# RG-LRU and pooling trunk on eight cores: row sums for tile 1's norm, roots first on ScalarE, weight casts in pieces

## The chip, the cores and the metric

The kernel runs on the 8 cores of one Trainium2 chip. Each core works on its own 2 of the 16 sequences, with no exchange between cores. The metric is device time in microseconds of the slowest core. TensorE, VectorE, ScalarE and GpSimd (PE, DVE, ACT and POOL in the profile) each work through their own list of instructions in order and wait on semaphores; SyncE (SP) only issues transfers, and GpSimd issues the transfers that cast float32 to bfloat16.

## The reference

For x of 2 x 2048 rows and 1024 columns per core:

- h = RMSNorm(x) * norm_g, and z = h @ W_in with 5120 columns: x_lru (1024), gate_lru (1024), x_pool (512), gate_pool (512), and two merge logits (1024 each).
- y_lru: causal depthwise convolution of x_lru over 4 positions, two block-diagonal 128 x 128 gates r and i, a = exp(-8 r softplus(-lambda)), u = sqrt(1 - a*a) * i * x, the scan h = a*h + u over time, times silu(gate_lru).
- y_pool: causal means over 2, 4, 8 and 16 positions minus x_pool, a 128 x 128 linear map per group, a scale, times silu(gate_pool).
- m = sigmoid(merge_lru) * (y_lru @ P_lru) + sigmoid(merge_pool) * (y_pool @ P_pool), x1 = x + m @ W_out, x2 = x1 + sigmoid(RMSNorm(x1) @ W_pg) * (p @ W_pe), and the output is RMSNorm(x2).

## The kernel before

**Phase 1** holds the time axis in the free dimension. There are 8 tiles of 512 positions (tile j is sequence j % 2), and each tile has 8 steps, one for each 128 columns of x_lru: 64 steps q, and 11 more to drain. In step q TensorE issues, each as 8 matmuls of 128x512 unless said otherwise: `xa` of step q (L580), the two gates `r` and `i` of step q-1 from `xcb` (L615, L617, one each), the LRU gate of step q-3, the merge logits `ma` and `mb` and the projections `pl` (8) and `pp` (4) of step n = q-11, and half of the pool inputs. So steps 0 to 10 hold some 27 matmuls, later ones 54 or 55. Every matmul of step q that reads `xcb` waits for ScalarE's last piece of step q-1.

Per step ScalarE copies the bank of `xa` to `xs` (L754) and `bx` (L757), takes the tanh of the gates, the exponential and square of `a` (L772 to L790), and at its end casts the convolved `bx` to `xcb` (L813). In odd steps it takes two roots (L764) right after `xs` and `bx`; the root lies in another function table than tanh, so a table load stands before and behind. VectorE adds three convolution taps into `bx` (L878), makes the scan's input (L884), scans (L977) and does the products. GpSimd keeps the halos, adds the pooling windows, clamps the argument of the root and issues the casting loads.

**Norm of a tile.** The projections read `hT`, which VectorE makes in 8 instructions from the transposed input, `norm_g` and 1/rms (L867). For tiles 2 to 7, ScalarE squares the rows of the tile with a running sum, four times 128x1024 (L708, `xin` and `xalt`), GpSimd takes the power -1/2 (L438, L441), and the result is broadcast through DRAM. SyncE loads one block of rows per step, one step ahead of its use. For tile 0 the squares of the transposed chunks are summed by VectorE (L907, L911) and one float32 matmul with `ones` sums over partitions (L586). For tile 1, whose transposed chunks `x1` lie in the still unused half of `w_m`, ScalarE squares 8 chunks of 128x512 at the end of steps 1 to 4 (L819), GpSimd adds them (L542, L546), the matmul with `ones` stands in step 5 (L607), and ScalarE makes 1/rms from it with a logarithm and an exponential (L716, L718). The tile's 8 norms stand in steps 6 and 7, four in each.

**Weights.** All weights come as float32. `w_f` and `w_m` are cast once into SBUF. The projection blocks (`wp`, a ring of three, one block per step, 768 KB in float32) are read and cast again from DRAM for n = 0 to 15 (steps 9 to 24, issued by GpSimd, L429, L430). In steps 19 to 22 GpSimd issues casts of all 8 blocks from DRAM to DRAM (`scr_wp`, L433, L434, 1.5 MB of float32 per step); from n = 16 on SyncE loads the blocks from there (L318). The weights of phase 2 are cast from DRAM to DRAM in one transfer each: `w_out` in step 26 (4 MB of float32), `w_ple_proj` in step 28 (1 MB), `w_ple_gate` in step 30 (4 MB).

**Phase 2** runs 32 tiles of 128 rows (L665, L679 and others), and is not touched by the change.

## Time and profile before

| | us |
|---|---|
| median of 3 runs | 1145.96 (1137.38 to 1146.27) |
| the profiled execution | 1143.69 |
| its span, slowest core (3) | 1142.2 |
| its fastest core (0) | 1114.5 |
| TensorE busy, core 3 | 1053.8 (92%) |
| VectorE, ScalarE, GpSimd busy | 885.0, 704.0, 401.0 |
| bytes read from, written to HBM | 135.57 MB, 33.04 MB |

The page and all views show core 3 unless another is named, and times count from its first instruction. A row of waits says which instruction waited for which, how long in all, how many times, and the longest. A stretch of the windows view gives the busy time of each engine with the number of its instructions in brackets; a busy TensorE can still run at half clock, so the number of its matmuls says more than its busy time. Some per cent of the matmul records can be missing.

### The profile page before, as it was taken

To read this page: it belongs to the slowest core of one execution; us is meant where nothing else is said; L and a number is where in the kernel's file an instruction comes from. 1 tells how busy PE (TensorE), PEld (TensorE's weight loads), DVE (VectorE), ACT (ScalarE), POOL (GpSimd) and SP (SyncE) were. 2 spreads that over 40 slices of the span, in tenths; PEclk is the share of its full clock that TensorE was granted. 3 is DMA by queue.
4 is the path that set the end of the run, shared out by engine and by line. 5 is a ranking of instruction groups with operands and counts; after the bars stand their busy time and mean duration, and the time that the engine had idled before them with its cause. 6 is when DMAs were issued, how large, how long until landed. Compare 5 with 4: busy or idle time off the path is not lost.

```text
span 1142.2 us, 19177 instructions; the slowest of 8 cores (1114.5 to 1142.2 us)
## 1 busy us (share of the span) xinstructions
PE 1053.8 (92%) x4900; PEld 474.7 (42%) x4900; DVE 885.0 (77%) x1171; ACT 704.0 (62%) x1129; POOL 401.0 (35%) x671
## 2 busy tenths in 40 slices
PE   3767899998899899999999999999999999999993
PEld 0223344443344334444444444444444444444441
DVE  4789989778779688997898898878425777777774
ACT  3877876656677476767776676766213555555553
POOL 3655644434433233342342242232002333333331
PEclk9978889998999989999999999999999999999997
DMA  8944874298377921432331221111662555555541
GB/s 147 194 106 96 111 171 110 47 136 148 85 95 170 167 60 47 127 115 66 111 113 55 65 84 38 57 38 56 201 232 88 164 163 177 164 161 166 174 135 75
DMA packets 68987, 134.61 MB, mean 118 GB/s; under 512 B 7552, under 2 KB 31232, under 8 KB 68480
## 3 DMA queue, kind: packets, MB, share of 16 engines
q1 hardware_dynamic: 49232, 104.35, 28.9%
q0 software_dynamic: 17776, 27.40, 17.7%
q10 hardware_dynamic: 1872, 1.62, 0.8%
q8 instruction: 43, 0.70, 0.3%
q14 instruction: 64, 0.52, 0.2%
HBM read 135.57 MB, written 33.04 MB: 148 GB/s over the span
## 4 chain that ended last, share of the span: by engine, by line
PE 56%; DVE 14%; issue 10%; DMA 9%; ACT 7%; POOL 3%; DVEq 1%; ACTq 0%; POOLq 0%; SPq 0%
PE ps L580 49%; DMA xin<-x 4%; DVE th L1035 3%; DVE xr L1026 3%; ACT junk L849 3%; DVE xr L1038 2%; PE qs L665 2%; DMA xT<-xT 2%; POOL stat L438 2%; DVE bx L878 2%; POOL stat L441 1%; PE qs L679 1%; DMA wp<-scr_wp 1%; DMA w_m_sb<-xT 1%; PE ps L615 1%
## 5 line engine op out<-in xcount | busy, mean ns | idle before, releaser
L580 PE MATMUL ps<-hT,w_f_sb 128*128 128x512 bf16 x1528 | 379.6, 395 | 14.0 <-ACT ba L772 9.5
L580 PEld LDWEIGHTS ps<-hT,w_f_sb 128*128 128x128 bf16 x1528 | 154.2, 101 | 209.8 <-issue 47.0
L580 PE MATMUL ps<-hT,w_m_sb 128*128 128x512 bf16 x1024 | 233.2, 381 | 0.0
L878 DVE SCALAR_TENSOR_TENSOR bx<-xs,cst,bx 128x512 f32<-128x512 f32 x192 | 186.8, 973 | 52.4 <-ACT bx L757 41.0
L580 PEld LDWEIGHTS ps<-hT,w_m_sb 128*128 128x128 bf16 x1024 | 100.7, 98 | 122.7 <-issue 6.4
L526 POOL TENSOR_SCALAR be<-be 128x512 f32<-128x512 f32 x64 | 63.2, 988 | 193.4 <-ACT be L790 192.2
L580 PE MATMUL ps<-x,wp 128*128 128x512 bf16 x512 | 121.8, 381 | 2.3 <-DMA wp<-scr_wp 2.3
L679 PE MATMUL qs<-w_pg_sb,x1nT 128*128 128x512 bf16 x512 | 120.9, 379 | 2.6 <-ACT x1nT L837 2.6
L665 PE MATMUL qs<-w_out_sb,mI 128*128 128x512 bf16 x512 | 115.5, 379 | 0.1
L754 ACT ACTIVATE xs<-ps 128x512 f32<-128x512 f32 x64 | 38.0, 594 | 105.9 <-PE ps L580 99.6
L438 POOL TENSOR_SCALAR stat<-stat 128x1 f32<-128x1 f32 (+1 forms) x70 | 37.5, 536 | 170.9 <-ACT x1n L842 137.6
L977 DVE TENSOR_TENSOR_SCAN be<-ba,carry,bx 128x512 f32<-128x512 f32 x64 | 87.4, 1366 | 8.0 <-DVE bx L884 8.0
L926 DVE SCALAR_TENSOR_TENSOR tha<-tha,ps 128x512 f32<-128x512 f32 x64 | 43.7, 683 | 64.0 <-PE ps L580 64.0
L830 ACT ACTIVATE th<-qs 128x512 f32<-128x512 f32 x64 | 38.1, 596 | 85.1 <-PE qs L679 85.1
L500 POOL COPY halo_a<-xs 128x3 f32<-128x3 f32 x64 | 19.0, 296 | 165.2 <-ACT xs L754 165.2
L580 PEld LDWEIGHTS ps<-x,wp 128*128 128x128 bf16 x512 | 50.2, 98 | 63.6 <-issue 5.5
L679 PEld LDWEIGHTS qs<-w_pg_sb,x1nT 128*128 128x128 bf16 x512 | 50.0, 98 | 62.9 <-issue 2.9
L580 PE MATMUL ps<-yb,wp 128*128 128x512 bf16 x256 | 66.9, 384 | 4.8 <-ACT bx L757 4.8
L665 PEld LDWEIGHTS qs<-w_out_sb,mI 128*128 128x128 bf16 x512 | 48.6, 98 | 53.9 <-issue 0.6
L1044 DVE SCALAR_TENSOR_TENSOR x1n<-xr,stat,g2b 128x1024 bf16<-128x1024 f32 x32 | 41.1, 1285 | 31.4 <-POOL stat L441 31.4
L1051 DVE SCALAR_TENSOR_TENSOR xr<-xr,stat,fg 128x1024 f32<-128x1024 f32 x32 | 41.1, 1285 | 30.4 <-POOL stat L441 30.4
L795 ACT ACTIVATE tha<-ps 128x512 f32<-128x512 f32 x64 | 38.7, 605 | 37.7 <-PE ps L580 30.1
(111 smaller groups left out, 1703.5 us busy)
## 6 DMA issues: line engine op xcount, KB each, us to landing
wp<-scr_wp SPq DMA_DIRECT2D x48, 384.0 KB, 3.8
xr<-x SPq DMA_DIRECT2D x32, 512.0 KB, 4.0
y<-xr SPq DMA_DIRECT2D x32, 512.0 KB, 2.6
xT<-xT SPq DMA_DIRECT2D x48, 256.0 KB, 5.1
xin<-x SPq DMA_DIRECT2D x22, 512.0 KB, 5.8
m_scr<-mT SPq DMA_DIRECT2D x64, 128.0 KB, 2.0
mI<-m_scr SPq DMA_DIRECT2D x16, 512.0 KB, 5.1
w_f_sb<-w_in POOLq DMA_DIRECT2D x24, 256.0 KB, 14.7
```

The costliest lines, as they stand in the source:

```text
L438: e.tensor_scalar(out=dst, in0=src, scalar1=1.0 / D, scalar2=EPS, op0=ALU.mult, op1=ALU.add).then_inc(p_sem, 1)
L526: e.tensor_scalar(out=be[r % 3][:], in0=be[r % 3][:], scalar1=1.0, scalar2=0.0, op0=ALU.min, op1=ALU.max).then_inc(p_cl, 1)
L580: ins = e.matmul(bank[:], lhsT=w[:, k, :], rhs=src[:, k, :], start=(k == 0), stop=(k == nk - 1))
L665: ins = e.matmul(bank[:], lhsT=mI[j % 3][:, k, (t % 2) * U:(t % 2) * U + U], rhs=w_out[:, k, h * 512:(h + 1) * 512], start=(k == 0), stop= ...
L679: ins = e.matmul(bank[:], lhsT=x1nT[b][:, k, :], rhs=w_pg[:, k, h * 512:(h + 1) * 512], start=(k == 0), stop=(k == 7))
L795: e.activation(out=tha[:], in_=bank[:], func=AF.Tanh, scale=0.5).then_inc(a_tm, 1)
L830: e.activation(out=th[h][:], in_=bank[:], func=AF.Tanh, scale=0.5).then_inc(a_th, 1)
L878: e.scalar_tensor_tensor(out=y[:], in0=xs[q % 2][:, i:i + T], scalar=col(CW + i * 8 + q % 8), in1=y[:], op0=ALU.mult, op1=ALU.add).then_in ...
L926: e.scalar_tensor_tensor(out=tha[:], in0=tha[:], scalar=1.0, in1=bank[:], op0=ALU.add, op1=ALU.mult).then_inc(v_ma, 1)
L977: e.tensor_tensor_scan(out=be[p % 3][:], data0=ba[p % 3][:], data1=bx[p % 4][:], initial=carry[:, seq, sp:sp + 1], op0=ALU.mult, op1=ALU.a ...
L1044: e.scalar_tensor_tensor(out=x1n[t % 3][:], in0=xr[t % 5][:], scalar=stat2[:, 1, t:t + 1], in1=g2b[:], op0=ALU.mult, op1=ALU.mult).then_in ...
L1051: e.scalar_tensor_tensor(out=xr[i % 5][:], in0=xr[i % 5][:], scalar=stat2[:, 3, i:i + 1], in1=fg[:], op0=ALU.mult, op1=ALU.mult).then_inc( ...
```

## The change

- **Tile 1.** The squares of 8 transposed chunks and GpSimd's 7 additions go. SyncE loads the 512 rows of tile 1 (2 MB) in steps 0 and 1, ScalarE squares them with running sums at the end of steps 1, 2 and 3 (1, 1 and 2 blocks), GpSimd takes the power in step 4, VectorE multiplies the identity by each block's 1/rms (four times 128x128), and the matmul with `ones` then gives 1/rms in every partition; ScalarE only copies it. The `x1` chunks are loaded two per step in steps 1 to 4. The norms stand in steps 5, 6 and 7 (2, 3 and 3).
- **ScalarE.** The two roots of an odd step stand ahead of `xs` and `bx`. A small exponential on a constant comes first in the program, and the work on `lru_lambda` moves behind the 1/rms of tile 0.
- **VectorE.** The three taps stand in a row, then the norms, then the scan's input. At the start the sums of tile 0 stand ahead of the constants.
- **Weights.** The projection blocks are cast for n = 0 to 7 only and stored from SBUF to `scr_wp` by SyncE (384 KB in steps 11 to 18); from n = 8 on SyncE loads them from there. `w_out`, `w_ple_gate` and `w_ple_proj` are cast in 8, 8 and 1 pieces (16 of 512 KB and one of 1 MB in float32), one in each even step from 20 to 52.

ScalarE in steps 4 and 5, from the square of `a` to the start of the next tanh; `hT<-w_m_sb` are squares of `x1` chunks, `xin` is a block of rows of tile 2, `be` are the roots. Before:

```order
L790 ACTIVATE be<-ba 128x512
L803 ACTIVATE xbs<-ps 128x512
L813 ACTIVATE xcb<-bx 128x512
L819 ACTIVATE hT<-w_m_sb 128x512 x2
L708 ACTIVATE xin,stat<-xin 128x1024
L754 ACTIVATE xs<-ps 128x512
L757 ACTIVATE bx<-ps,cst 128x512
L716 ACTIVATE rbc<-ps,cst 128x512
L718 ACTIVATE rbc<-rbc 128x512
L764 ACTIVATE be<-be 128x512 x2
L772 ACTIVATE ba<-ps,cst 128x512
```

The same place on ScalarE after the change:

```order
L810 ACTIVATE be<-ba 128x512
L823 ACTIVATE xbs<-ps 128x512
L833 ACTIVATE xcb<-bx 128x512
L718 ACTIVATE xin,stat<-xin 128x1024
L768 ACTIVATE be<-be 128x512 x2
L775 ACTIVATE xs<-ps 128x512
L778 ACTIVATE bx<-ps,cst 128x512
L783 ACTIVATE rbc<-ps 128x512
L790 ACTIVATE ba<-ps,cst 128x512
```

The squares are gone from here, the roots have moved ahead of `xs`, and logarithm and exponential have become one copy.

GpSimd in steps 18 and 19, from one step's carry to the next one's halos. Before:

```order
L550 COPY carry<-be 128x1
L429 DMA wp<-w_proj_lru 128x1024
L430 DMA wp<-w_proj_pool 128x512
L433 DMA scr_wp<-w_proj_lru 256x1024
L434 DMA scr_wp<-w_proj_pool 256x512
L500 COPY halo_a<-xs 128x3
L448 COPY xs<-halo_a 128x3
```

GpSimd after the change, from step 19's halos through step 20:

```order
L517 COPY halo_a<-xs 128x3
L473 COPY xs<-halo_a 128x3
L534 TENSOR_TENSOR pb<-xbs 128x526
L537 TENSOR_TENSOR pb<-pb 128x524
L547 TENSOR_SCALAR be<-be 128x512
L561 COPY carry<-be 128x1
L517 COPY halo_a<-xs 128x3
L473 COPY xs<-halo_a 128x3
L455 DMA scr_wout<-w_out 128x1024
L547 TENSOR_SCALAR be<-be 128x512
```

Step 19 issues no transfer any more, and step 20 one piece of `w_out`.

SyncE's transfers from the start up to step 9. Before, and then after the change:

```order
L340 DMA x0<-xT 128x512 x8
L302 DMA w_m_sb<-xT 128x512 x8
L299 DMA xin<-x 128x1024
L299 DMA xT3<-x 128x1024
L299 DMA xin<-x 128x1024
L299 DMA xT3<-x 128x1024
L311 DMA xT3<-xT 128x512 x3
```

```order
L354 DMA x0<-xT 128x512 x8
L307 DMA xin<-x 128x1024
L307 DMA xT3<-x 128x1024
L307 DMA hT2<-x 128x2x1024
L310 DMA w_m_sb<-xT 128x512 x8
L301 DMA xin<-x 128x1024
L301 DMA xT3<-x 128x1024
L301 DMA xin<-x 128x1024
L301 DMA xT3<-x 128x1024
L319 DMA xT3<-xT 128x512 x3
```

The rows of tile 1 (the first three behind `x0`) now go ahead of the `x1` chunks and of the rows of tile 2.

The diff, cut to its core:

```diff
@@ norms
-        return [(1, k) for k in {6: (0, 1, 2, 3), 7: (4, 5, 6, 7)}.get(s, ())]
+        return [(1, k) for k in {5: (0, 1), 6: (2, 3, 4), 7: (5, 6, 7)}.get(s, ())]
@@ sync
-                    if q < 4:
+                    if q < 6:
                         e.wait_ge(a_xs, q + 1)
-                        load_x1(2 * q)
-                        load_x1(2 * q + 1)
-                    if q in (4, 5):
-                        e.wait_ge(a_xs, q + 1)
-                        load_rows(q - 4)
-                    if q in (6, 7):
+                    if q == 0:
+                        load_rows1(0, 1, xin[:], d_xin)
+                        load_rows1(1, 1, xalt, d_xalt)
+                    if q == 1:
+                        load_rows1(2, 2, x23, d_x23)
+                    if q in (1, 2, 3, 4):
+                        load_x1(2 * q - 2)
+                        load_x1(2 * q - 1)
+                    if 4 <= q < 8:
                         load_rows(q - 4)
...
-                    if 16 <= n + 2 < NQ:
+                    if 0 <= n < 8:
+                        store_wp(n)
+                    if 8 <= n + 2 < NQ:
                         load_wp(n + 2)
@@ gpsimd
+                def cast_weights(i):
+                    if i < 8:
+                        e.dma_start(out=scr_wout[:, i], in_=w_out_d[:, i]).then_inc(d_scrw, 16)
+                    elif i < 16:
+                        e.dma_start(out=scr_wpg[:, i - 8], in_=w_pg_d[:, i - 8]).then_inc(d_scrw, 16)
+                    else:
+                        e.dma_start(out=scr_wpe, in_=w_pe_d).then_inc(d_scrw, 16)
...
-                    if 9 <= q < 25:
-                        load_wp(q - 9)
...
-                    if 19 <= q < 23:
-                        cast_proj(q - 19)
-                    if q == 26:
-                        e.dma_start(out=scr_wout, in_=w_out_d).then_inc(d_scrw, 16)
-                    if q == 28:
-                        e.dma_start(out=scr_wpe, in_=w_pe_d).then_inc(d_scrw, 16)
-                    if q == 30:
-                        e.dma_start(out=scr_wpg, in_=w_pg_d).then_inc(d_scrw, 16)
+                    if q == 4:
+                        rstd(stat1[:, 0, 1, :], stat1[:, 1, 1, :], a_s1, 4, p_s1, 0, 4)
...
+                    if 9 <= q < 17:
+                        load_wp(q - 9)
+                    if q >= 20 and q % 2 == 0 and (q - 20) // 2 < 17:
+                        cast_weights((q - 20) // 2)
...
-                    if 1 <= q <= 4:
-                        for k in range(2 * q - 2, 2 * q):
...
-                                e.tensor_tensor(out=sq1[:, 3, :], in0=sq1[:, 3, :], in1=sq1[:, k % 3, :],
-                                                op=ALU.add).then_inc(p_s1, 1)
@@ tensor
-                        e.wait_ge(p_s1, 7)
-                        e.matmul(bank[:], lhsT=ones[:], rhs=sq1[:, 3, :], start=True, stop=True).then_inc(full, 1)
+                        e.wait_ge(v_s0, 11)
+                        e.matmul(bank[:], lhsT=ones[:], rhs=thb[:], start=True, stop=True).then_inc(full, 1)
@@ scalar
-                        spread_rms(1)
-                    if q % 2 == 1 and 3 <= q <= NQ + 1:
...
+                        bank = filled1(e, "rb", 1)
+                        e.wait_ge(v_h, 8)
+                        e.activation(out=rbc[:], in_=bank[:], func=AF.Copy).then_inc(a_rb, 1)
...
+                    for b in {1: (0,), 2: (1,), 3: (2, 3)}.get(q, ()):
+                        square_rows1(b)
@@ vector
-                    if q % 8 == 7 or q == 6:
-                        for c in now:
-                            norm(*c)
-                        now = []
...
+                    if q < NQ:
+                        for i in range(3):
+                            tap(q, i)
+                    for c in now:
+                        norm(*c)
+                    if q == 4:
+                        e.wait_ge(p_s1, 2)
+                        for b in range(4):
+                            e.tensor_scalar(out=thb[:, b * 128:(b + 1) * 128], in0=tha[:, 0:128],
+                                            scalar1=stat1[:, 1, 1, b:b + 1], scalar2=None, op0=ALU.mult).then_inc(v_s0, 1)
+                    if 0 <= p < NQ:
                         input_of_scan(p)
```

## Rows read from the trace of the kernel before

**Rows 1.** Span and granted clock of three of the eight cores.

```profile
core 0: 1114.5 us, clock 0.979
...
core 3: 1142.2 us, clock 0.965
...
core 7: 1138.4 us, clock 0.969
```

**Rows 2.** Windows, core 3: stretch, length, busy us (instructions) of PE, PEld, DVE, ACT, POOL; clock.

```profile
0.00:120.00 120.00, 71.26 (x251) 27.44 (x252) 90.15 (x138) 83.82 (x134) 63.22 (x110) 0.89 0.71 137
120.00:240.00 120.00, 120.00 (x524) 52.90 (x524) 103.69 (x141) 85.27 (x139) 57.60 (x100) 0.94 0.59 108
240.00:320.00 80.00, 69.78 (x295) 29.61 (x294) 57.57 (x76) 47.44 (x78) 30.20 (x50) 0.91 0.69 122
...
360.00:420.00 60.00, 53.46 (x225) 22.80 (x224) 45.50 (x59) 36.76 (x60) 20.94 (x30) 0.89 0.61 129
420.00:780.00 360.00, 360.00 (x1670) 163.18 (x1669) 311.16 (x404) 259.19 (x416) 123.61 (x195) 1.00 0.26 76
```

**Rows 3.** The same view of core 7.

```profile
240.00:320.00 80.00, 68.18 (x282) 28.60 (x281) 54.56 (x70) 45.34 (x73) 29.39 (x47) 0.88 0.63 115
...
360.00:420.00 60.00, 54.25 (x243) 23.87 (x242) 47.46 (x61) 40.53 (x65) 22.21 (x33) 0.97 0.63 132
```

**Rows 4.** The same view of core 0.

```profile
240.00:320.00 80.00, 76.75 (x350) 34.84 (x356) 66.92 (x87) 56.68 (x92) 35.49 (x57) 1.00 0.72 132
```

**Rows 5.** Waits of ScalarE, core 3, 230 to 320: total us, times, longest us.

```profile
ACT xin L708 <- DMA xin<-x: 21.8, 3, 10.8
```

**Rows 6.** The same view of 340 to 420.

```profile
ACT xin L708 <- DMA xin<-x: 15.3, 2, 13.0
```

**Rows 7.** DMA issues in 230 to 320: count, KB each, median us to landing.

```profile
xin<-x SPq DMA_DIRECT2D x4, 512.0 KB, 13.6
```

**Rows 8.** The same view of 340 to 420.

```profile
scr_wpg<-w_ple_gate POOLq DMA_DIRECT2D x1, 2048.0 KB, 20.4
```

**Rows 9.** The same view of 420 to 780.

```profile
xin<-x SPq DMA_DIRECT2D x8, 512.0 KB, 4.5
```

**Rows 10.** Waits of TensorE in the first 120 us: total us, times, longest us.

```profile
PE ps L615 <- ACT xcb L813: 18.7, 8, 4.2
...
PE ps L607 <- POOL hT L546: 5.6, 1, 5.6
```

**Rows 11.** Timeline of the start: start us, us, engine, line, operation.

```profile
12.04 4.67 DVE L911 TENSOR_TENSOR thi<-thi,be 128x512 f32<-128x512 f32 x6
13.88 0.56 POOL L407 DMA_DIRECT2D w_f_sb<-w_in  x1 [10.72 <-DMA x<-xT]
...
16.85 2.05 PE L586 MATMUL ps<-thi,ones 128*128 128x512 f32 x2 [16.85 <-DVE thi L911]
```

**Rows 12.** Timeline of step 5 and of the last norms of tile 1.

```profile
65.21 2.94 POOL L546 TENSOR_TENSOR hT<-hT 128x512 f32<-128x512 f32 x2 [2.98 <-ACT hT L819]
65.39 1.64 DVE L987 SCALAR_TENSOR_TENSOR bx<-thi,bx 128x512 f32<-128x512 f32 x1
...
66.46 0.57 ACT L754 ACTIVATE xs<-ps 128x512 f32<-128x512 f32 x1
...
70.47 1.28 ACT L716 ACT_TABLE_LOAD   x1 [2.77 <-PE ps L607]
...
81.84 0.61 ACT L754 ACTIVATE xs<-ps 128x512 f32<-128x512 f32 x1
...
90.89 0.68 DVE L987 SCALAR_TENSOR_TENSOR bx<-thi,bx 128x512 f32<-128x512 f32 x1
...
92.75 5.82 DVE L867 SCALAR_TENSOR_TENSOR hT<-w_m_sb,cst,rbc 128x512 bf16<-128x512 f32 x4
```

**Rows 13.** Timeline of ScalarE in an odd step of the even stretch.

```profile
631.90 0.60 ACT L754 ACTIVATE xs<-ps 128x512 f32<-128x512 f32 x1 [3.31 <-PE ps L580]
...
634.48 1.15 ACT L764 ACTIVATE be<-be 128x512 f32<-128x512 f32 x2
```

More of the change, by code:

```diff
@@ L313, in load_wp, with store_wp @@
                 def load_wp(n):
-                    if n == 16:
-                        e.wait_ge(d_scrp, 128)
+                    if n < 16:
+                        e.wait_ge(d_scrp, 16 * (n - 7))
                     filled1(e, "pp", n - 3)
                     e.dma_start(out=wp[n % 3][:], in_=scr_wp[n % 8]).then_inc(d_wp[n % 3], 16)
+                def store_wp(n):
+                    e.wait_ge(d_wq[n % 3], 32 * (n // 3 + 1))
+                    if n >= 1:
+                        e.wait_ge(d_scrp, 16 * n)
+                    e.dma_start(out=scr_wp[n], in_=wp[n % 3][:]).then_inc(d_scrp, 16)
                 def store_m(n):
@@ L377, in _ @@
                         e.dma_start(out=g2b[:], in_=g2_d.partition_broadcast(128)).then_inc(d_g2b, 16)
[L378 removed]
+                        e.dma_start(out=w_pe[:], in_=scr_wpe).then_inc(d_wpg, 16)
                     if q == NQ + GLAG + 3:
@@ L729, in _ @@
                     e.activation(out=be[k % 3][:], in_=x0[:, k, :], func=AF.Square).then_inc(a_s0, 1)
-                e.wait_ge(v_zero, 1)
-                spread_rms(0)
+                bank = filled1(e, "rb", 0)
+                e.activation(out=rbc[:], in_=bank[:], func=AF.Ln, scale=1.0 / D, bias=col(EP)).then_inc(a_rb, 1)
+                e.wait_ge(a_rb, 1)
+                e.activation(out=rbc[:], in_=rbc[:], func=AF.Exp, scale=-0.5).then_inc(a_rb, 1)
+                e.wait_ge(d_cst, 16)
+                e.activation(out=cst[:, TMP:TMP + 8], in_=cst[:, LAM:LAM + 8], func=AF.Exp, scale=-1.0).then_inc(a_sp, 1)
+                e.wait_ge(a_sp, 2)
+                e.activation(out=cst[:, TMP:TMP + 8], in_=cst[:, TMP:TMP + 8], func=AF.Ln, bias=1.0).then_inc(a_sp, 1)
                 e.wait_ge(v_cst, 2)
-                e.wait_ge(v_ch, 1)
                 for q in range(LAST):
@@ L748, in _ @@
                         e.dma_start(out=rbc[:], in_=rs_scr[m].rearrange("p b -> (p b)").partition_broadcast(128)).then_inc(d_rb, 16)
+                    if q % 2 == 1 and 3 <= q <= NQ + 1:
+                        for i in (q - 3, q - 2):
+                            e.wait_ge(p_cl, i + 1)
+                            e.activation(out=be[i % 3][:], in_=be[i % 3][:], func=AF.Sqrt, scale=-1.0,
+                                         bias=1.0).then_inc(a_sq, 1)
                     if q < NQ:
@@ L759, in _ @@
                     if q == 5:
-                        spread_rms(1)
-                    if q % 2 == 1 and 3 <= q <= NQ + 1:
-                        for i in (q - 3, q - 2):
-                            e.wait_ge(p_cl, i + 1)
-                            e.activation(out=be[i % 3][:], in_=be[i % 3][:], func=AF.Sqrt, scale=-1.0,
-                                         bias=1.0).then_inc(a_sq, 1)
+                        bank = filled1(e, "rb", 1)
+                        e.wait_ge(v_h, 8)
+                        e.activation(out=rbc[:], in_=bank[:], func=AF.Copy).then_inc(a_rb, 1)
                     r = q - 1
@@ L813, in _ @@
                         e.activation(out=xcb[q % 2][:], in_=bx[q % 4][:], func=AF.Copy).then_inc(a_xcb, 1)
-                    if 1 <= q <= 4:
-                        for k in range(2 * q - 2, 2 * q):
-                            e.wait_ge(d_xc[k], 32)
-                            if k >= 3:
-                                e.wait_ge(p_s1, max(k - 3, 1))
-                            e.activation(out=sq1[:, k % 3, :], in_=x1[:, k, :], func=AF.Square).then_inc(a_s1, 1)
+                    for b in {1: (0,), 2: (1,), 3: (2, 3)}.get(q, ()):
+                        square_rows1(b)
                 e.wait_ge(v_m, NQ)
@@ L911, in _ @@
                     e.tensor_tensor(out=thi[:], in0=thi[:], in1=be[k % 3][:], op=ALU.add).then_inc(v_s0, 1)
+                e.wait_ge(d_cst, 16)
+                e.tensor_scalar(out=cst[:, HBA:HBA + 16], in0=cst[:, BA:BA + 16], scalar1=0.5, scalar2=None,
+                                op0=ALU.mult).then_inc(v_cst, 1)
+                e.tensor_scalar(out=cst[:, HPSC:HPSC + 4], in0=cst[:, PSC:PSC + 4], scalar1=0.5, scalar2=None,
+                                op0=ALU.mult).then_inc(v_cst, 1)
+                e.wait_ge(p_idf, 2)
+                e.tensor_copy(out=ident[:], in_=tha[:, 0:128]).then_inc(v_id, 1)
                 e.wait_ge(a_rb, 2)
```

104 lines of the change are left out of this document (42 added, 62 removed).

## The prediction

> **What bounds the kernel now.** I read the spans of the cores first, then the windows of the slowest, then the waits inside the windows that are not full. The cores differ by 28 us although they do the same work [rows 1], so something outside the instruction lists differs among them. The reader is to see in the windows of core 3 that TensorE is the bound where nothing disturbs it: from 420 to 780 it is busy all the time and issues 1670 matmuls in 360 us, 4.64 per us [rows 2]. I use that rate to turn missing matmuls into time, since it holds both idle time and half clock.
>
> Three stretches fall short of it [rows 2]. From 0 to 120 core 3 records 251 of 557 (120 x 4.64), so 66 us are short; part of that is loading, the rest is the chain through ScalarE and VectorE in steps with only some 27 matmuls. From 240 to 320 it records 295 of 371: 76 / 4.64 = **16.4 us**. From 360 to 420 it is 225 of 278: 53 / 4.64 = **11.4 us**. A fourth, 120 to 240, has a busy TensorE but 524 of 557: 33 / 4.64 = 7.1 us, at a granted clock of 0.94, so part of it ran at the lower level of 1.2 GHz. Core 7 loses (371 - 282) / 4.64 = 19.2 and (278 - 243) / 4.64 = 7.5 us in the two middle stretches [rows 3], core 0 only (371 - 350) / 4.64 = 4.5 us in the first of them [rows 4]. So the spread of the cores is mostly there.
>
> The waits name the cause of the middle stretches: ScalarE stands in its queue at a block of rows that hasn't landed, 21.8 us in 3 waits [rows 5] and 15.3 us in 2 [rows 6], and behind it stand `xs`, the taps, `xcb` and then TensorE. These row loads take 13.6 us to land there [rows 7] against 4.5 in the even stretch [rows 9]. The casts in flight are those of `scr_wp` in the first stretch and of `w_ple_gate` in the second, which takes 20.4 us alone [rows 8].
>
> **The change, part by part, for core 3.**
>
> Casts. The first stretch now carries 1.5 MB of float32 per step for `scr_wp` beside 0.75 MB for the ring; after the change steps 19 to 24 carry no ring casts and half a MB every second step. That is the source traffic cut from 2.25 to 0.25 MB per step. `w_out` and `w_ple_gate` likewise come as 16 pieces instead of two transfers of 4 MB. A piece is an eighth of the 4 MB transfer; an eighth of 20.4 us [rows 8] is 2.6 us, and with it a row load would land in some 4.5 + 2.6 = 7.1 us. ScalarE waits 3.31 us for TensorE before `xs` in an odd step anyway [rows 13], and the load is issued about a step (11.7 us) ahead, so 7.1 us is covered. I take both losses as gone, -16.4 and -11.4. The bounds are nothing gained (0) and all of it.
>
> Steps 11 to 18 gain a store of 384 KB each on SyncE's queue, ahead of the loads of `xT`. The row loads of 512 KB land in 4.5 us [rows 9]; with a store ahead of one it is below 9 us, for blocks used a step later. Nothing, with the same cover; if that were gone, up to 4 us a step.
>
> Here the Trainium skill speaks against the change. The page "DMA: Bandwidth & Descriptors", section "Rules for kernel authors", asks for transfers of at least 1 MiB and for many small ones to be coalesced. By that the 16 pieces would be the worse form; the trace shows no TensorE wait on a cast, only on loads that run beside a long one, so I hold the length of the cast for what costs. What the rule would do here is the second rival.
>
> Tile 1's 1/rms. In step 5 `xs` of the step stands at 66.46 and that of step 6 at 81.84, so 15.4 us [rows 12]. In it ScalarE waits 2.77 us for the matmul with `ones`, loads a table in 1.28 us [rows 12] and makes logarithm and exponential, at about 0.6 each as two roots take 1.15 [rows 13]. That is 5.25 us; the copy gives back 0.6: **-4.65**. TensorE's own wait of 5.6 us before that matmul [rows 10] lies in the same time and isn't counted again. The row squares of tile 1 replace eight chunk squares at like cost in elements (4 x 1024 for 8 x 512): 0. The four products with the identity are a quarter of a tap each, below 1 us for all, beside ScalarE's long step: 0. The first table comes earlier: the sums of tile 0 end at 16.7 and are a chain of six in 4.67 us that began at 12.04, while the sixth chunk had only just landed at 13.88 [rows 11]. Two more chunks come behind it, so the data allow little: **-0.6** (bounds 0 and -2).
>
> On the table the page "ScalarE: Activation LUTs", section "What ACT_TABLE_LOAD costs", adds a drain to the load and counts 2.66 us for a switch; by it this part would gain 1.4 us more. The trace has the next activation at 70.47 + 1.3 us, so it shows no drain, and I count 1.28.
>
> GpSimd's additions. Seven go. Beside one pair (65.21, 2.94 us) a VectorE product takes 1.64 us, without one 0.68 [rows 12]: almost 1 us lost per VectorE instruction that overlaps. TensorE waits 18.7 us for `xcb` in 8 waits up to 120 [rows 10], and taps lie ahead of `xcb`. The chain also runs through ScalarE's own list, which doesn't get shorter, so I take **-2** (bounds 0 and -7).
>
> Order. In the even stretch the roots fit: 1.28 + 1.15 = 2.43 us in front of `xs`, where ScalarE idles 3.31 [rows 12, 13]. Worth 0, since TensorE is the bound there. With a block of rows ahead (1.25 us) it is 3.7, which would make `xs` 0.4 us late. In step 7 the last norms of tile 1 now end at 92.75 + 5.82 = 98.57 [rows 12], 7.6 us behind that step's `xs`. After the change roots (2.4), `xs` and `bx` (1.3), three taps (2.5 to 4) and three norms (3 to 4.4) precede that point, 9.2 to 12.1 us. TensorE needs them for step 8, so: **+1.5** (bounds 0 and +4). In later tiles the two last norms end 3 to 4 us later than now, in a step of 11.7 us; they still fit. Taps in a row give `xcb` one or two VectorE instructions earlier; 0.
>
> Start: -4.65 - 0.6 - 2 + 1.5 = -5.75. **Sum**: -16.4 - 11.4 - 5.75 = -33.6, so the span of core 3 goes from 1142.2 to 1108.6. The profiled execution took 1143.69, 1.5 more than the span, which gives 1110. It is 2.3 below the median of the runs shown (1145.96). Core 7 would come to 1138.4 - 19.2 - 7.5 - 5.75 = 1105.9 [rows 1], so core 3 stays the slowest. What is late next in the middle stretches is nothing: TensorE is full there.
>
> **Rivals.**
>
> *Rows late at the start* (0.10). SyncE now carries 2 MB more in the steps where the casts of `w_f` land, and the first block of tile 2 stands behind the last `x1` chunks. If it comes 4 to 6 us late at the head of step 5, the gain of the start is lost: 1110 + 5.75 = 1116. For it: the DMA engines are 0.71 busy over the first 120 us, against 0.26 in the even stretch [rows 2]. Against: the weights are issued four steps ahead of use.
>
> *Pieces collide* (0.03, slower). Every piece falls in an even step, where blocks of rows and `xT` chunks are loaded as well. Now four steps of casting cost 16.4 us, 4.1 each [rows 2]. If each of the 17 pieces cost that, it would be 70 us: 1110 + 70 = 1180. It decides from (33.6 + 11.5) / 17 = 2.7 us per piece upward, 11.5 being 1%. Against: a row load stalls where its landing triples, and a piece is an eighth of the transfer that did this. This is what the rule of "DMA: Bandwidth & Descriptors" would make of the pieces.
>
> *Half of the stalls stay* (0.12). They might come from the other cores' traffic rather than from this core's casts, as cores 0 and 3 differ that much [rows 2, 4]. All cores cut their traffic, so at most half of 27.8 stays: 1110 + 14 = 1124.
>
> *The clock gives back more* (0.12). The 7.1 us at lower clock from 120 to 240 follow a start with an idle TensorE; cores without them exist (core 0's mean is 0.979 against 0.965 [rows 1]). With a denser start they vanish: 1103.
>
> *The change does less than it says* (0.02): some other stage is later than now by as much, and the time is the same.
>
> **How the numbers follow.** Forecast 0.61, 1110. From 1097 (clock gained, and GpSimd's additions at -7) to 1124 (half the stalls stay) the range leaves out some 2 in 10. A change of 1%, 11.5 us, is what a measurement can tell. Faster by over 1% are all cases but the pieces, the last rival and the worst tail of the third: 0.93. Same 0.04, slower 0.03.
>
> **What would show it.** Right: windows of 20 us between 240 and 420 with some 93 matmuls on all cores, no ScalarE wait on `xin` above 2 us there, a spread of the cores under 15 us, step 5 of some 11 us, and no table load ahead of the copy to `rbc`. Wrong: a ScalarE wait on a block of rows in steps 1 to 5, TensorE idle at the first matmul of a tile for `hT`, or ScalarE waits on `xin` in every even step from 20 to 52.

## The result, and the profile after

| | before | after |
|---|---|---|
| median of 20 runs, us | 1143.06 | 1137.39 |
| lowest | 1137.38 | 1133.56 |
| ratio, with its 95% interval | | 0.9955 [0.9936, 0.9973] |
| profiled execution | 1143.69 | 1133.56 |
| its slowest core | 3 (1142.2) | 0 (1132.0) |
| spread of the cores | 28 | 11 |

The forecast was 1110, with 1097 to 1124. The measured time is outside: 0.45% faster, 5.7 us where 33.6 were expected. In some executions of every kernel one or more pairs of cores show a lower granted clock and run longer; single times and segments below are from executions and cores without that ("none" where a kernel had no such execution), while some ratios take in executions in which a pair or two had it.

The spans and granted clocks of the cores after, to set beside [rows 1]:

```profile
core 0: 1132.0 us, clock 0.975
...
core 3: 1126.6 us, clock 0.978
...
core 7: 1130.0 us, clock 0.975
```

Core 3 has 15.6 us less than in [rows 1], but core 0 has 17.5 us more and is now the slowest. So the change takes away a loss that only some cores had and adds one that all have. The mean of the eight spans hardly moves, from 1128.1 to 1126.0 us.

Windows of core 3 after, in the columns of [rows 2]:

```profile
0.00:120.00 120.00, 67.27 (x244) 26.42 (x245) 78.11 (x135) 77.26 (x124) 49.86 (x101) 0.87 0.73 148
120.00:240.00 120.00, 112.88 (x513) 50.10 (x512) 107.46 (x142) 89.68 (x144) 52.67 (x91) 0.99 0.66 134
240.00:320.00 80.00, 77.48 (x359) 34.72 (x358) 69.97 (x92) 56.83 (x92) 30.02 (x46) 1.00 0.42 108
...
360.00:420.00 60.00, 59.31 (x275) 26.63 (x273) 54.05 (x72) 42.42 (x70) 21.68 (x36) 1.00 0.38 101
420.00:780.00 360.00, 358.19 (x1659) 162.04 (x1658) 312.47 (x404) 257.40 (x410) 118.16 (x200) 1.00 0.31 83
```

Against [rows 2], at 4.64 matmuls per us, the middle stretches give back (359 - 295) / 4.64 = 13.8 us and (275 - 225) / 4.64 = 10.8 us; the other three lose 1.5, 2.4 and 2.4 us. A window full before (x1670) is no longer full.

Where the start goes is in the waits of core 0 in the first 120 us, total us, times, longest; first those of ScalarE:

```profile
ACT xin L718 <- DMA xin<-x: 12.5, 1, 12.5
ACT be L740 <- DMA x<-xT: 6.3, 4, 2.0
```

and those of TensorE:

```profile
PE ps L626 <- ACT xcb L833: 24.1, 5, 16.2
...
PE ps L591 <- DVE hT L884: 9.1, 1, 9.1
```

One ScalarE wait of 12.5 us is new, and TensorE's longest wait for `xcb` is 16.2 us, against 4.2 in [rows 10]. The timeline of ScalarE at the head of step 5, start and duration in us (`be` are the roots):

```profile
59.81 0.62 ACT L833 ACTIVATE xcb<-bx 128x512 bf16<-128x512 f32 x1
72.90 1.06 ACT L718 ACTIVATE xin<-xin 128x1024 f32<-128x1024 f32 x1 [12.46 <-DMA xin<-x]
73.86 0.19 ACT L718 ACTIVATION_READ_ACCUMULATOR xin<-xin 128x1 f32 x1
74.07 1.28 ACT L768 ACT_TABLE_LOAD   x1
75.36 1.15 ACT L768 ACTIVATE be<-be 128x512 f32<-128x512 f32 x2
76.42 0.58 ACT L775 ACTIVATE xs<-ps 128x512 f32<-128x512 f32 x1
```

The square of tile 2's first block of rows stands ahead of table, roots and `xs`. Nothing in this kernel needs that square before step 9; it merely stands first in the queue. Its load, on SyncE's queue in the same execution:

```profile
55.02 0.82 SPq L310 DMA_DIRECT2D w_m_sb<-xT  x2
55.94 0.54 SPq L301 DMA_DIRECT2D xin<-x  x1
```

It is issued at 55.94 behind the last two chunks of `x1`, and lands some 17 us later. The transfers of core 0 from 26 to 70 us (packets and MB; then the issues with their KB and median us to landing), after:

```profile
DMA packets 4231, 9.06 MB, mean 206 GB/s; under 512 B 454, under 2 KB 454, under 8 KB 4228
w_f_sb<-w_in POOLq DMA_DIRECT2D x11, 256.0 KB, 23.2
w_m_sb<-xT SPq DMA_DIRECT2D x8, 256.0 KB, 16.4
xin<-x SPq DMA_DIRECT2D x2, 512.0 KB, 12.9
```

and before:

```profile
DMA packets 3926, 7.95 MB, mean 181 GB/s; under 512 B 440, under 2 KB 440, under 8 KB 3923
w_f_sb<-w_in POOLq DMA_DIRECT2D x11, 256.0 KB, 12.1
w_m_sb<-xT SPq DMA_DIRECT2D x8, 256.0 KB, 10.6
xin<-x SPq DMA_DIRECT2D x2, 512.0 KB, 5.5
```

Each of these three kinds takes 1.5 to 2.4 times as long to land. The rows of tile 1 (2 MB) now go into a stretch in which the casts of `w_f` already keep the engines busy; that they are what slows the others is the likely reason, but no run adds or takes away these loads alone. The Trainium skill ("DMA: Bandwidth & Descriptors", section "Queues, rings and completion order") says that each DMA engine alternates between the queues it has work for, a packet of each in turn; the trace agrees so far as GpSimd's casts and SyncE's loads both became slower together.

The second loss, in later tiles, is seen in step 31 of core 0, the last of a tile. The timeline:

```profile
379.87 1.06 ACT L718 ACTIVATE xin<-xin 128x1024 f32<-128x1024 f32 x1 [4.84 <-DMA xin<-x]
...
381.04 1.28 ACT L768 ACT_TABLE_LOAD   x1
382.33 1.15 ACT L768 ACTIVATE be<-be 128x512 f32<-128x512 f32 x2
383.39 0.58 ACT L775 ACTIVATE xs<-ps 128x512 f32<-128x512 f32 x1
...
384.75 4.35 DVE L895 SCALAR_TENSOR_TENSOR bx<-xs,cst,bx 128x512 f32<-128x512 f32 x3 [5.12 <-ACT bx L778]
...
389.02 2.77 DVE L884 SCALAR_TENSOR_TENSOR hT<-xT,cst,rbc 128x512 bf16<-128x512 f32 x2
...
392.04 3.56 PE L591 MATMUL ps<-hT,w_f_sb 128*128 128x512 bf16 x8 [3.87 <-DVE hT L884]
```

The reader is to see a chain over three engines: ScalarE waits 4.84 us for a block of rows; table and roots stand between it and `xs`; VectorE idles 5.12 us, and its norms stand behind the taps; TensorE needs those norms for the next tile and idles 3.87 us, in a stretch where it bounds the kernel. The page sums TensorE's waits for these norms over the run, last column the idle time before the group and what ended it:

```profile
L591 PE MATMUL ps<-hT,w_f_sb 128*128 128x512 bf16 x1528 | 369.6, 387 | 14.4 <-DVE hT L884 14.4
```

Not all of it is the loss in later tiles: 9.1 us of the 14.4 are one wait before 120 us, for the norms of tile 1, as the waits above show. From 180 to 780 the same wait is 5.3 us in 4 times on core 0 and 1.8 to 6.8 us over the eight cores.

### The profile page after: what moved, and what is told of

Read it like the earlier page. It is cut to its first block, busy times and chain, and to the rows that moved or that the text cites. A ratio compares the mean times of both kernels' runs of the same rounds, so it can differ in the third digit from the quotient of the medians.

```text
span 1132.0 us, 19199 instructions; the slowest of 8 cores (1120.9 to 1132.0 us)
## 1 busy us (share of the span) xinstructions
PE 1038.2 (92%) x4900; PEld 471.5 (42%) x4900; DVE 883.2 (78%) x1175; ACT 704.6 (62%) x1128; POOL 377.5 (33%) x656
## 3 DMA queue, kind: packets, MB, share of 16 engines
q0 software_dynamic: 15440, 21.11, 13.6%
## 4 chain that ended last, share of the span: by engine, by line
PE 66%; DVE 12%; issue 8%; DMA 7%; ACT 4%; POOL 1%; DVEq 1%; SPq 0%; ACTq 0%; POOLq 0%
PE ps L591 45%; PE qs L676 8%; PE qs L689 7%; DMA xin<-x 5%; DVE bx L895 4%; DVE hT L884 3%; PE qs L696 2%; DMA wp<-scr_wp 1%; PE ps L628 1%; PE tp L705 1%; DVE th L1043 1%; PE ps L626 1%; ACT bx L778 1%; DMA x<-xT 1%; DVE bx L901 1%
## 5 line engine op out<-in xcount | busy, mean ns | idle before, releaser
L591 PE MATMUL ps<-hT,w_f_sb 128*128 128x512 bf16 x1528 | 369.6, 387 | 14.4 <-DVE hT L884 14.4
L895 DVE SCALAR_TENSOR_TENSOR bx<-xs,cst,bx 128x512 f32<-128x512 f32 x192 | 192.8, 1004 | 85.7 <-ACT bx L778 71.1
L591 PEld LDWEIGHTS ps<-hT,w_f_sb 128*128 128x128 bf16 x1528 | 151.7, 100 | 202.5 <-issue 31.1
L775 ACT ACTIVATE xs<-ps 128x512 f32<-128x512 f32 x64 | 37.9, 593 | 94.3 <-PE ps L591 88.4
L985 DVE TENSOR_TENSOR_SCAN be<-ba,carry,bx 128x512 f32<-128x512 f32 x64 | 84.2, 1315 | 14.4 <-DVE bx L901 14.4
L463 POOL TENSOR_SCALAR stat<-stat 128x1 f32<-128x1 f32 (+1 forms) x71 | 36.4, 513 | 173.3 <-ACT x1n L858 139.7
L547 POOL TENSOR_SCALAR be<-be 128x512 f32<-128x512 f32 x64 | 54.6, 853 | 118.9 <-ACT be L810 118.9
L517 POOL COPY halo_a<-xs 128x3 f32<-128x3 f32 x64 | 16.3, 255 | 208.2 <-ACT xs L775 208.1
L591 PE MATMUL ps<-yb,wp 128*128 128x512 bf16 x256 | 65.7, 379 | 0.0
```

Source lines behind the costliest of these rows:

```text
L547: e.tensor_scalar(out=be[r % 3][:], in0=be[r % 3][:], scalar1=1.0, scalar2=0.0, op0=ALU.min, op1=ALU.max).then_inc(p_cl, 1)
L591: ins = e.matmul(bank[:], lhsT=w[:, k, :], rhs=src[:, k, :], start=(k == 0), stop=(k == nk - 1))
L775: e.activation(out=xs[q % 2][:, 3:T + 3], in_=bank[:], func=AF.Copy).then_inc(a_xs, 1)
L895: e.scalar_tensor_tensor(out=y[:], in0=xs[q % 2][:, i:i + T], scalar=col(CW + i * 8 + q % 8), in1=y[:], op0=ALU.mult, op1=ALU.add).then_in ...
L985: e.tensor_tensor_scan(out=be[p % 3][:], data0=ba[p % 3][:], data1=bx[p % 4][:], initial=carry[:, seq, sp:sp + 1], op0=ALU.mult, op1=ALU.a ...
```

## The experiments

I compare kernels by the start of `xs` (ScalarE's first copy of a step) in the timelines of ScalarE. The table gives that start in steps 5, 8, 16 and 63 in us, and the length of eight steps in between. 94.1 us is a stretch in which TensorE is full. "Time" is the lowest of the kernel. Runs whose names begin with a, b and c were made on three chips, on which the kernel before had its lowest run at 1136.4, 1138.8 and 1135.1. The last column, "mean span", is the mean over all cores with a granted clock of 0.965 or more, in all executions of the kernel; the kernel before has 1126.0, 1125.5 and 1127.4 there on the three chips. Single cores spread around it by 3 to 8 us (one standard deviation), so it tells more than the one core whose segments stand beside it.

| kernel (core) | 5 | 8 | 16 | 16-24 | 24-32 | 32-40 | 40-48 | 63 | time | mean span |
|---|---|---|---|---|---|---|---|---|---|---|
| before (3) | 66.5 | 102.8 | 191.7 | 111.1 | 103.7 | 95.9 | 94.1 | 773.1 | | |
| before (0) | 64.8 | 101.1 | 183.3 | 97.7 | 102.6 | 93.8 | 94.1 | 748.1 | | |
| after (3) | 76.8 | 109.9 | 194.6 | 97.4 | 95.5 | 96.2 | 94.7 | 755.2 | | |
| after (0) | 76.4 | 109.3 | 198.5 | 96.3 | 100.9 | 94.1 | 95.2 | 762.2 | 1133.6 | 1128.7 |
| a1_casts_only (3) | 64.5 | 100.9 | 183.6 | 94.3 | 94.1 | 94.1 | 94.1 | 736.7 | 1114.4 | 1109.5 |
| a2_compute_only (3) | 73.0 | 106.1 | 191.4 | 105.6 | 104.7 | 94.2 | 94.1 | 766.6 | 1145.4 | 1137.8 |
| a3_row_late (3) | 64.2 | 98.2 | 183.3 | 97.3 | 96.6 | 96.9 | 96.5 | 747.8 | 1123.3 | 1114.5 |
| a4_norms_first (3) | 73.6 | 104.7 | 193.7 | 94.1 | 94.1 | 94.5 | 94.9 | 747.8 | 1123.4 | 1117.7 |
| b1_late_and_first (3) | 62.3 | 94.4 | 183.1 | 94.1 | 94.5 | 95.4 | 94.9 | 739.8 | 1113.2 | 1107.5 |
| b2_casts_roots (0) | 68.9 | 98.4 | 185.7 | 95.7 | 95.4 | 95.9 | 95.4 | 745.6 | 1115.0 | 1110.2 |
| b3_rows_early (3) | 63.6 | 97.0 | 181.6 | 95.5 | 96.5 | 95.9 | 94.7 | 740.8 | 1123.1 | 1115.6 |
| b4_casts_taps (0) | 65.7 | 105.0 | 190.4 | 94.2 | 94.2 | 94.1 | 94.1 | 743.6 | none | 1110.7 |
| c1_casts_both (0) | 67.8 | 101.8 | 187.4 | 96.9 | 95.0 | 94.8 | 94.6 | 745.7 | 1122.8 | 1115.3 |
| c2_roots_back (3) | 60.5 | 92.7 | 177.2 | 94.9 | 94.1 | 94.1 | 94.1 | 731.0 | 1108.4 | 1103.0 |
| c3_roots_back_12 (3) | 63.0 | 94.3 | 177.1 | 94.9 | 94.1 | 94.1 | 94.1 | 730.9 | 1108.4 | 1103.3 |
| c4_late_first_again (3) | 62.8 | 95.0 | 186.1 | 94.1 | 94.4 | 94.1 | 94.1 | 739.3 | 1111.9 | 1107.8 |

**The two halves apart.** First the kernel before with only the weight part (projection blocks cast eight times and stored from SBUF, the other weights cast in 17 pieces):

```diff
-                    if 9 <= q < 25:
-                        load_wp(q - 9)
...
+                    if 9 <= q < 17:
+                        load_wp(q - 9)
+                    if q >= 20 and q % 2 == 0 and (q - 20) // 2 < 17:
+                        cast_weights((q - 20) // 2)
```

> The kernel before with the weight part of the change alone (blocks stored from SBUF, casts in pieces); tile 1, the roots, the taps and the norms as before. Theory A (the casts' gain is real, the start lost it): the start stays as before, steps 20 to 24 and 30 to 34 lose 16 and 6 us less on the slowest core, and the stores in steps 11 to 18 cost 3 to 6; so 12 to 18 us faster than before, clearly faster than the changed kernel. Rival B (the casts in pieces bring little by themselves, since waits for rows come back elsewhere): within 6 us of before, like the changed kernel. If the stores are what slows steps 12 to 15, they take 5 us more here too; if the new order does, they take as long as before.

Measured: a ratio to the kernel before of 0.9719 with an interval of [0.9558, 0.9879], lowest run 1114.4, which is more than the 12 to 18 us expected. The windows of core 3:

```profile
240.00:320.00 80.00, 80.00 (x372) 36.32 (x371) 69.84 (x90) 59.87 (x95) 29.91 (x47) 1.00 0.43 105
360.00:420.00 60.00, 60.00 (x279) 27.20 (x278) 51.07 (x66) 44.51 (x71) 22.18 (x36) 1.00 0.29 75
```

Both middle stretches are full: (372 - 295) / 4.64 = 16.6 us and (279 - 225) / 4.64 = 11.6 us against [rows 2], where 16.4 and 11.4 were forecast. This part alone gives core 3 a span of 1105.1, 37.1 us less than before. Core 3 had most to win: in the mean span it is 16.5 us (1126.0 to 1109.5).

Then the change without that part:

> The changed kernel with the weight part of before (ring casts to n = 15, casts from DRAM to DRAM in steps 19 to 22, 26, 28 and 30). Theory A: the start has the wait of some 12 us for tile 2's first rows in step 5 and is 5 us later than before at step 8; the middle stalls of before are all there; 3 to 8 us slower than before. Rival B (the start part gains as forecast and something in the weight part loses): 5 us faster than before.

```profile
240.00:320.00 80.00, 72.69 (x320) 31.69 (x319) 63.28 (x81) 53.02 (x86) 33.03 (x54) 0.96 0.72 128
360.00:420.00 60.00, 52.19 (x233) 22.97 (x232) 49.06 (x61) 40.72 (x66) 22.34 (x33) 0.94 0.51 124
```

Measured: 1.0042 [0.997, 1.0114]. The stalls stay, and the late start (step 5 at 73.0) is there too. The ratio can't be told from 1, but the lowest run is 9.0 us above that of the kernel before on the same chip, and the mean span 11.8 us above. So the gain is all in the weights, and the rest of the change takes from it.

**The late block of rows.** The changed kernel, with one square moved from the head of step 5 to its end:

```diff
-                    if i is not None:
+                    if i is not None and i != 0:
                         square_rows(i)
...
+                    if q == 5:
+                        square_rows(0)
```

> The changed kernel, with ScalarE's square of the first block of tile 2 moved from the head of step 5 to its end, behind xcb. Theory A: the wait for these rows no longer stands ahead of the roots and xs; 9 to 12 us of the 12.5 come back, so 1126 to 1129 against 1137. Rival C (the DMA queues are so late that the next block or the x1 chunks take the wait's place): 0 to 4 us come back.

Measured: 0.979 [0.9687, 0.9892], lowest 1123.3. Step 5 begins at 64.2 in place of 76.8 on core 3, 12.6 us earlier, and step 8 at 98.2 in place of 109.9; the lowest run comes down by 10.2 us, where 9 to 12 were expected. The timeline of ScalarE there:

```profile
61.89 1.28 ACT L768 ACT_TABLE_LOAD   x1
64.24 0.58 ACT L775 ACTIVATE xs<-ps 128x512 f32<-128x512 f32 x1
66.00 1.28 ACT L790 ACT_TABLE_LOAD   x1
71.71 1.04 ACT L718 ACTIVATE xin<-xin 128x1024 f32<-128x1024 f32 x1
```

No idle time stands before the square now. The other way round, the block is loaded in step 2 and squared at its old place:

```diff
-                    if 4 <= q < 8:
+                    if q == 2:
+                        load_rows(0)
+                    if 5 <= q < 8:
                         load_rows(q - 4)
```

> The changed kernel with the load of tile 2's first block issued in step 2, ahead of the last four x1 chunks, instead of in step 4 behind them; ScalarE's list is unchanged. Theory A (the block was late only because it stood last in a full queue): the wait of 12.5 us in step 5 falls below 2, and the total to 1124 to 1128; the x1 chunks land 3 us later and nobody waits. Rival C (the queue as a whole is too slow): the wait moves to the norms of tile 1 and the total stays above 1132.

Measured: step 5 at 63.6, step 8 at 97.0, lowest run 1123.1. Two different edits that share only the wait give the same 12 to 13 us, so the wait is the cause of the late start. What they don't mend is the later tiles, which stay at 94.7 to 97.3 us.

**The order on VectorE.** The changed kernel, with the norms of a tile's last step ahead of the taps:

```diff
+                    if q % 8 == 7:
+                        for c in now:
+                            norm(*c)
+                        now = []
                     if q < NQ:
                         for i in range(3):
                             tap(q, i)
```

> The changed kernel, with VectorE's norms of the last step of each tile ahead of the taps, as before the change. If the order costs (TensorE waits 14.4 us in 5 times for the norms of the next tile), these waits shrink by a third to a half and it gains 3 to 6 us; if those waits only follow late rows, it is within 2 us of the changed kernel.

Measured: 0.9735 [0.967, 0.98], lowest 1123.4. The late start stays (73.6), steps 5 to 8 take 31.1 in place of 33.1 us, and eight steps from step 16 on take 94.1 to 94.9 us on core 3. The lowest run is 10.2 us below the changed kernel's, where 3 to 6 were expected, and TensorE has no wait for `hT` from 180 to 780 on any core. Both mends together:

> The changed kernel with both edits of the earlier runs: tile 2's first block squared at the end of step 5, and the norms of a tile's last step ahead of the taps. Theory A (two separate faults, a wait at the head of step 5 and late norms at the end of every tile): the gains add, so 1110 to 1114. Rival C (both edits remove the same wait): no more than either alone, 1122 to 1125.

Measured: 1113.2, 1114.3 and 1114.9. Repeated on the chip of the last runs:

> The kernel with the first rows of tile 2 squared late and the norms of step 7 first, unchanged, on the same chip as the three before it. Its earlier runs gave 1113 to 1115; it is the measure for the two kernels that move the roots back, and for the interval of the whole gain over the kernel before: a ratio of 0.973 to 0.98 is expected.

Measured: 0.9784 [0.975, 0.9819], lowest 1111.9. Each mend alone takes about 10 us from the lowest run of the changed kernel, both take about 20, so the two losses are separate and nearly add.

**Which order costs it?** The weight part alone, with the roots first on ScalarE, or with taps in a row and the norms behind them, or with both.

> The kernel before with the weight part of the change and the roots ahead of xs and bx; norms and taps as before. Theory A (late norms come from the place of the norms, and the roots add to it only where the norms stand behind the taps): steps of 11.7 to 11.8 us from step 24 on as in the run with the weight part alone, and the total within 4 us of its 1114. Rival D (the roots ahead of xs are what delays the last step of a tile): 5 to 12 us slower than 1114.

> The kernel before with the weight part of the change, the taps in a row and all norms behind them; the roots as before, behind xs and bx. Theory A: the last step of each of seven tiles becomes 1 to 3 us longer and the total 6 to 14 us more than the 1114 of the weight part alone. Rival D (the place of the norms is harmless, the roots do it): within 3 us of 1114.

> The kernel before, with the weight part and both order changes (roots first on ScalarE, taps in a row with the norms behind them), without the new 1/rms of tile 1. Theory A, the two orders together cost in the later tiles: eight steps from step 16 on take 95 to 98 us as in the changed kernel, where the weight part with either order alone took 94.1 to 95.4; the time then comes out near 1128 to 1138. Theory B, the slow tiles of the changed kernel come from what it does at the start (a late start spreads the cores, or the rows of tile 1): then each eight steps from 24 on take 94.1 to 94.3 us and the time is 1120 or less plus what the start costs. Steps 5 to 8 tell of the start: 36.4 with neither order, 29.5 with roots first, 39.2 with the taps in a row; both together should give about 32.

Measured: a lowest run of 1115.0 with roots first, none with the taps in a row, and 1122.8 with both, whose ratio is 0.9934 [0.9843, 1.0025]. With the taps in a row eight later steps take 94.1 to 94.2 us, as with neither order, so my theory that the norms alone, being late, stop TensorE has fallen: in later tiles that order is free. It costs where tile 1 is made, in steps 5 to 8 (39.2 us against 36.4). With roots first alone they take 95.4 to 95.9 us on core 0, so this order is not free.

TensorE's waits say what the two orders do together; they are read from 180 to 780 on all eight cores of each kernel. It waits for `hT` only where both orders stand: 1.8 to 6.8 us in the changed kernel, 3.6 to 9.4 in a3_row_late, 0 to 6.6 in c1_casts_both. With the norms of the last step ahead of the taps (a4_norms_first, b1_late_and_first, b2_casts_roots) it never does, and with the roots behind (b4_casts_taps) it does once, for 0.3 us. This is the chain of step 31: roots first ties `xs` to the block of rows, and the taps in a row tie the norms to `xs`. With roots first alone another wait is left, for the product that empties a bank of PSUM; on core 0 of b2_casts_roots:

```profile
PE ps L625 <- DVE thg L989: 4.7, 4, 1.5
```

How much the pair costs beyond its parts is less sure. In mean span the weight part has 1109.5, with roots first 1110.2, with the taps in a row 1110.7 and with both 1115.3, so the pair costs about 4 us more than its parts. In the timelines it doesn't show: both orders take 558.3 us from step 16 to 63 on core 0, roots first alone 559.9 and neither 553.2 (core 3). The 1128 to 1138 that theory A gave for both orders didn't come.

Nor does the chain account for all of the slow tiles: eight steps from 24 on took 100.9 us on core 0 of the changed kernel and 95.5 on core 3. The wait for `hT` at their end is 3.87 us on core 0 and 0.2 on core 3. Why a block lands late on one core and not on the other isn't settled.

At the start the roots first give nothing either. In b2_casts_roots steps 5 to 8 shrink to 29.5 us, but the five steps before them take 42.3 us against 39.0 in a1_casts_only and steps 8 to 11 take 28.8 us against 23.5 to 24.7; from step 0 to step 11 it is 100.5 us, against 98.8 to 100.2 on cores 2 to 5 of a1_casts_only.

**The roots back.** Both mends, and the roots behind `xs` and `bx` again, in all steps or only from step 12 on:

```diff
-                    if q % 2 == 1 and 3 <= q <= NQ + 1:
-                        for i in (q - 3, q - 2):
-                            e.wait_ge(p_cl, i + 1)
-                            e.activation(out=be[i % 3][:], in_=be[i % 3][:], func=AF.Sqrt, scale=-1.0,
-                                         bias=1.0).then_inc(a_sq, 1)
                     if q < NQ:
...
+                    if q % 2 == 1 and 3 <= q <= NQ + 1:
+                        for i in (q - 3, q - 2):
+                            e.wait_ge(p_cl, i + 1)
+                            e.activation(out=be[i % 3][:], in_=be[i % 3][:], func=AF.Sqrt, scale=-1.0,
+                                         bias=1.0).then_inc(a_sq, 1)
```

> The changed kernel with the first rows of tile 2 squared at the end of step 5, the norms of step 7 of a tile ahead of the taps, and the roots behind xs and bx again. Theory A, roots first costs up to 1.3 us in each later tile and gives back some us at the start: steps 5 to 8 take 33 to 36 us in place of 31.3 to 32.1, steps 8 to 11 come down from 26.0 to about 24.4, each later eight steps take 94.1 us, and the last xs begins within 3 us of the kernel that keeps roots first (735 to 740). Theory B, roots first costs nothing once the norms stand ahead: later tiles stay at 94.1 to 95.4, the start loses 2 to 4 us, and the time is 2 to 4 us above 1113 to 1115.

> As the run before, but with the roots first until step 11 and behind xs and bx from step 12 on. Theory A: the start of the kernel with roots first throughout (steps 5 to 8 at 31.3 to 32.1 us) and the later tiles at 94.1, so the last xs begins at 732 to 737 and the time is 1108 to 1113. Theory B: nothing is gained over roots first throughout, 1113 to 1115.

Measured: 1108.4, 1108.5 and 1110.7 with the roots back everywhere (0.9752 [0.9643, 0.9861]), 1108.4 to 1111.0 from step 12 on (0.975 [0.9705, 0.9794]); on the same chip roots first throughout gave 1111.9 to 1113.8 (c4_late_first_again). Theory A was right on the time and had the place wrong. The later tiles are full with the roots back, but on this chip they are nearly so with roots first too (94.1 to 94.4 us on core 3 of c4_late_first_again). Nor is it the start: with the roots back everywhere step 5 begins at 60.5 in place of 63.0 on core 3, and by step 16 the two are level (177.2 and 177.1). What the roots first cost lies between steps 11 and 16, where TensorE has just become full: 65.1 us on core 3, in place of 56.9 with the roots back from step 12, and 61.5 against 57.1 as the mean of the eight cores. The windows there, of core 3, with roots first and with the roots back from step 12:

```profile
150.00:190.00 40.00, 34.84 (x149) 15.05 (x148) 38.21 (x50) 29.95 (x50) 22.97 (x30) 0.91 0.65 153
150.00:190.00 40.00, 39.48 (x184) 17.64 (x182) 38.45 (x54) 28.04 (x48) 18.68 (x31) 1.00 0.65 161
```

With roots first TensorE idles 5.2 us, 2.7 of them for the bank that `thg` empties and 2.4 for `xcb`, and its granted clock is 0.91 in place of 1.00. The changed kernel has the same waits on core 0 from 120 to 240, 7.0 us for `xcb` and 3.6 for `thg`. ScalarE of core 0 in step 5, roots back:

```profile
61.43 0.60 ACT L770 ACTIVATE xs<-ps 128x512 f32<-128x512 f32 x1 [0.72 <-PE ps L591]
61.92 0.77 ACT L773 ACTIVATE bx<-ps,cst 128x512 f32<-128x512 f32 x1
62.58 0.60 ACT L778 ACTIVATE rbc<-ps 128x512 f32<-128x512 f32 x1
63.20 1.28 ACT L782 ACT_TABLE_LOAD   x1
64.49 1.15 ACT L782 ACTIVATE be<-be 128x512 f32<-128x512 f32 x2
```

`xs` goes 0.72 us after ScalarE came free, and the table and roots (2.4 us) stand behind it, beside VectorE's taps. And step 31 in that kernel, core 0, to set beside step 31 above:

```profile
355.56 1.06 ACT L718 ACTIVATE xin<-xin 128x1024 f32<-128x1024 f32 x1 [3.61 <-DMA xin<-x]
...
356.62 0.58 ACT L770 ACTIVATE xs<-ps 128x512 f32<-128x512 f32 x1
...
357.04 0.75 DVE L886 SCALAR_TENSOR_TENSOR hT<-xT,cst,rbc 128x512 bf16<-128x512 f32 x1 [0.15 <-DMA xT<-xT]
...
357.97 4.49 DVE L897 SCALAR_TENSOR_TENSOR bx<-xs,cst,bx 128x512 f32<-128x512 f32 x3 [0.18 <-POOL xs L473]
```

The block is late here too, by 3.61 us, but the norms are done before `xs`'s taps need VectorE, and TensorE does not stop. This kernel and c3_roots_back_12 are the best of the study, level with each other.

## Why the prediction was wrong

**Casts, -16.4 and -11.4: right.** a1_casts_only gave 16.6 and 11.6 us. The store of 384 KB in steps 11 to 18, priced at nothing, cost nothing: steps 11 to 16 took 58.7 to 59.2 us on cores 2 to 5 of a1_casts_only, against 59.1 on core 0 before and 61.0 as the mean of its eight. The rival that half the stalls stay fell. In the first stretch ring casts, casts of `scr_wp` and the one transfer for `w_out` went together; which of them gave the 16.6 us no run separates.

**The pieces: right.** With 17 of them in steps 20 to 52, eight steps took 94.1 to 94.3 us. The Trainium skill ("DMA: Bandwidth & Descriptors", section "Rules for kernel authors") asks for transfers of 1 MiB and more; here casts of 4 MB cut into eighths, one in every second step, were worth 11.6 us in one stretch (360 to 420), and ScalarE's waits for rows from 340 to 420 fell from 15.3 [rows 6] to 0.6 us. No run cuts the transfer without spreading it, so which of the two does it stays open.

**The row squares of tile 1, priced 0: the step that failed.** I costed the squares in elements and gave their 2 MB of loads no price of their own, although the DMA engines' 0.71 busy stood in [rows 2]. The loads take 1.5 to 2.4 times as long, and the first block of tile 2, issued behind them, holds ScalarE for 9.2 to 12.5 us by core. Taking that wait away was worth 10.2 us in the lowest run (a3_row_late), against a forecast gain of 5.75 for the whole start. A ScalarE wait on a block in steps 1 to 5 was also one of my signs of being wrong. My rival "rows late at the start" named mechanism and place exactly, but took 4 to 6 us and gave it 0.10. The size could have been had: in the stretch of the casts of `scr_wp` a block took 13.6 us to land [rows 7], and the cover at the head of step 5 is a few us. For blocks beside pieces and stores I built on the 4.5 us of the quiet stretch [rows 9], and for the start I had no landing time at all. The argument against the rival, weights being issued four steps ahead, was about TensorE, and it is ScalarE that waits.

**The rest of the start (-4.65, -0.6, -2, +1.5): right as a sum.** With the wait out of the way and the order unchanged (a3_row_late) step 8 begins at 98.2 on core 3, 4.6 us earlier than in the kernel before, and at 95.7 on core 0, 5.4 us earlier; -5.75 was forecast. The terms one by one weren't measured, since three of them overlap. Of the table load the trace shows 1.28 us and the next activation 0.01 us behind it (74.07, 75.36), so the second half of the 2.66 us that the Trainium skill gives ("ScalarE: Activation LUTs", section "What ACT_TABLE_LOAD costs"), a drain of about 1.4, isn't seen here; I had assumed that.

**Order in later tiles, "they still fit": the second step that failed.** I set roots, taps and norms against the idle time of an undisturbed step, and had `xs` 0.4 us late. I had not asked what happens when the block of rows ahead of them is late, by 4.84 us at its worst on core 0 between 240 and 420. Before the change VectorE's norms didn't hang on `xs`, so such a wait ended in slack; after it they do, and TensorE waits for them, 1.8 to 6.8 us by core from 180 to 780. TensorE idle for `hT` was another of my signs of being wrong. Roots first cost even with the norms ahead, and there mostly between steps 11 and 16, which I had not worked out: some 4 us of the mean span (c4_late_first_again against c3_roots_back_12). By the table this and the start cost core 3 about 755.2 - 736.7 = 18.5 us at step 63 against the weight part alone, of which 9.0 had gone by step 8, another 2.0 by step 16, and the rest in later tiles.

**Core 3 stays the slowest: wrong.** I summed on the core that had most to win. Core 0 had only 4.5 us of stalls [rows 4] and paid the same start, so it went up. Working the sum on core 0 as well would have shown how thin the gain was once a cost falls on all cores.

**The clock.** The rival of a clock that gives more had something in it: from 120 to 240 core 3 issues 552 matmuls at a granted clock of 1.00 in a1_casts_only, against 524 at 0.94 in [rows 2], which is 6.0 us. In the changed kernel the clock rose as well (0.99), but idle TensorE time, 7.1 us in that window, took the place of it.

## What to carry to other kernels

An instruction that isn't urgent but stands first in an in-order queue makes its transfer urgent; put such work at the end of the step, or issue its load early enough for the worst landing time in the trace, not the median of a quiet stretch. Before reordering two engines, ask what chain the two new orders make together: here TensorE's wait for the norms came only with both. An order that fits into the idle time of the even stretch must also be tried against the stretch in which the bound engine has just become full. And make the sum for the best core as well as the worst, because a cost shared by all cores decides once the worst core's loss is gone.
